# A hybrid diffusion step: fixed homes for six expert weight chunks, an opening with fewer modulation chunks, and key products computed once per tile

## What was changed

1. **Fixed homes.** Chunks 0 to 2 of a turn lie in the three ring slots, chunks 3 to 5 in buffers that are idle by then (xt joined with gla_in, s_gla, the back of qkvp, a part of proj). A chunk is loaded for the next turn when PE has done the same chunk of this turn. The first turn's six chunks are all issued ahead of the job list. The buffer gla_in becomes the back of xt_gla, and the back half of s_gla is zeroed again at the start of layer 1.
2. **Opening.** Four modulation chunks of layer 0 come first, and their 16 columns are added as mod_first; the other eight stand at eight later places (two more before the products dk and dv). The constant table is issued after the second q, k, v chunk, and PE waits for it and for the parameters only after those products. POOL issues the convolution taps first and the other parameters once the fourth modulation chunk has landed.
3. **Key products.** qk and kk are computed once per tile (tile 0 in batch 0, tiles 1 and 2 in batch 1); ScalarE copies them into the buffer gate, and VectorE reads them there. brow and POOL's product for it go: beta enters lt as a per-row scalar, in four operations per direction. Beta leaves the right-hand side of the solve and is put on its result and on the tail decay.
4. **gate_rows(l, 0)** moves behind the last branch product.
5. **Row index.** slots_in, the scatter matrix and the second pick come ahead of the job list.

The diff, cut to its core:

```diff
+MOD_LATE = (range(4, 12), range(6, 12))
...
+        def expert_part(l, j, u):
+            half = CHUNK_W // 2
+            if j < RING:
+                at = (dense_end[l] + j) % RING * CHUNK_W + u * half
+                return ring[:, at:at + half]
+            return ((xt_gla[:, 2 * half:3 * half], s_gla[:, :]), (qkvp[:, 1536:1536 + half], xt_gla[:, 0:half]),
+                    (xt_gla[:, half:2 * half], proj[:, 0:half]))[j - RING][u]
...
-                    for j in range(6):
+                    for j in range(4):
                         mod_rows(0, j)
                         mod_columns(0, j)
...
-                pe.wait_ge(sem(f"params{l}_in"), 16 * 7)
+                pe.wait_ge(sem("taps_in"), 16 * DEPTH)
...
-                gate_rows(l, 0)
-                mod_rows(l, 6)
+                mod_rows_at(l, 0)
...
                         pe.matmul(ps[:, :], c("ones"), gd(d, "y"), start=True, stop=True).then_inc(ready, 1)
-                        ps, ready = take(pe, ("brow", n))
-                        pe.matmul(ps[:, :], c("ones"), gd(d, "m"), start=True, stop=True).then_inc(ready, 1)
-                        ps, ready = take(pe, ("qk", n))
+                    for t in ((0,), (1, 2), ())[p]:
+                        ps, ready = take(pe, ("qk", l, t))
                         heads(ps, k_t, q_t, ready)
-                        ps, ready = take(pe, ("kk", n))
+                        ps, ready = take(pe, ("kk", l, t))
                         heads(ps, k_t, k_t, ready)
...
+                for i, name in ((6, "dk"), (7, "dv")):
+                    mod_columns_at(l, i)
+                    mod_rows_at(l, i)
...
                     chunk_end["branch", l, s] = ("branch", l, s, T - 1, 1)
+                gate_rows(l, 0)
...
-                    pe.wait_ge(sem(f"expert_chunk{j % RING}_in"), q * 64 + 32 * (j // RING + 1))
+                    pe.wait_ge(sem(f"expert_chunk{j}_in"), (q + 1) * 32)
...
-                if j == 0:
+                if j == 1:
+                    sp.wait_ge(sem("expert_gate_full"), q + 1)
+                elif j == 3:
                     sp.wait_ge(sem("expert_up_full"), q + 1)
-                elif j == 1:
+                elif j == 4:
                     sp.wait_ge(sem("expert_down_used"), q + 1)
-                elif j == 2:
+                elif j == 5:
                     sp.wait_ge(sem("expert_out_full"), q * 2 + 2)
-                elif j == 4:
-                    sp.wait_ge(sem("expert_gate_full"), q + 1)
                 else:
-                    sp.wait_ge(sem("expert_chunk_used"), q * 2 + (1 if j == 3 else 2))
+                    sp.wait_ge(sem("expert_chunk_used"), q * 2 + (1 if j == 0 else 2))
...
+                sp.wait_ge(sem("branch_normed"), l * 3 + 2)
+                sp.wait_ge(sem("gla_out"), 64 * (l + 1))
+                for u in range(2):
+                    load_part(l, 3, u, u)
                 for j in range(RING):
                     reusable(dense_end[l] - RING + j)
-                    load_pair(l, j, (0, 1))
+                    for u in range(2):
+                        load_part(l, j, u, u)
+                    if j == 0:
+                        full(sp, ("branch", l, 2, T - 1, 1))
+                        load_part(l, 4, 0, 0)
+                full(sp, ("htok", l, T - 1, 1))
+                load_part(l, 4, 1, 1)
+                load_part(l, 5, 0, 0)
+                sp.wait_ge(sem("rows_out"), 16 * T * (l + 1))
+                load_part(l, 5, 1, 1)
...
-                        pair_used(j, n if j < RING else n + 1)
-                        load_pair(l, j, experts)
+                        pair_used(j, n)
+                        for u in range(2):
+                            load_part(l, j, u, experts[u])
...
+            pool.wait_ge(slot_in[0], 32)
...
                         act.activation(gd(d, "dt"), gd(d, "dt"), ACT.Exp).then_inc(sem("dt_exp"), 1)
+                        for t in (((0,), ()), ((1,), (2,)), ((), ()))[p][d]:
+                            for name in ("qk", "kk"):
+                                ps, free = full(act, (name, l, t))
+                                act.activation(scores(t, name), ps[:, :], ACT.Copy).then_inc(free, 1)
...
-                        dve.tensor_tensor(gd(d, "a"), psq[:, :], gd(d, "dt"), ALU.mult).then_inc(freeq, 1)
-                        dve.tensor_tensor(gd(d, "lt"), psk[:, :], gd(d, "dt"), ALU.mult).then_inc(freek, 1)
-                        dve.tensor_tensor(gd(d, "lt"), psb[:, :], gd(d, "lt"), ALU.mult).then_inc(freeb, 1)
+                        drained(dve, ("kk", l, t))
+                        for h in range(H):
+                            ins = dve.scalar_tensor_tensor(out=gd(d, "lt", h), in0=scores(t, "kk")[:, h * P:(h + 1) * P],
+                                                           scalar=col(BETA + at + h, 1), in1=gd(d, "dt", h), op0=ALU.mult, op1=ALU.mult)
+                        ins.then_inc(sem("lower_set"), 1)
+                        drained(dve, ("qk", l, t))
+                        dve.tensor_tensor(gd(d, "a"), scores(t, "qk"), gd(d, "dt"), ALU.mult).then_inc(sem("intra_set"), 1)
...
                 pick(before, (0, 1), (0, 0))
+                slots_in(before + l)
+                slots_kept(before, first=True)
+                back_set(before)
+                pick(before + 1, (2, 3), (0, 0))
...
                     .then_inc(sem("jobs_listed"), 1)
                 turns = turns_of(dve, l)
-                slots_in(before + l)
-                slots_kept(before, first=True)
-                back_set(before)
-                pick(before + 1, (2, 3), (0, 0))
```

More of the change, by code:

```diff
@@ L274, in gd, with scores @@
             return u_gdn[:, at:at + W5] if h is None else u_gdn[:, at + h * P:at + (h + 1) * P]
+        def scores(t, name):
+            at = (max(t - 1, 0) * 2 + ("qk", "kk").index(name)) * W5
+            return gate[:, at:at + W5]
         def square(m):
@@ L1322, in mod_rows_in, with mod_rows_in_at @@
                 act.activation(mrow[:, :], ps[:, :], ACT.Copy).then_inc(free, 1)
+            def mod_rows_in_at(l, i):
+                if i < len(MOD_LATE[l]):
+                    mod_rows_in(l, MOD_LATE[l][i])
             for l in range(DEPTH):
                 if l == 0:
-                    for j in range(6):
+                    for j in range(4):
                         mod_rows_in(0, j)
```

163 lines of the change are left out of this document (90 added, 73 removed).

## What the kernel has to compute

```
u = x * (1 + scale1) + shift1                         # six modulation vectors from w_mod
qkv, z, ..., merge_logit = split(u @ w_in)
o_gdn  = gated DeltaNet, forward and backward, on q, k, v   (short conv, unit norm)
o_gla  = gated linear attention, forward and backward
o_diff = differential softmax attention
x = layernorm(ALPHA*x + gate1 * (sum_b sigmoid(merge_b) * (o_b @ w_branch_b)) @ w_out)
h = x * (1 + scale2) + shift2
f = top-2 of 16 experts: (silu(h @ w_gate) * (h @ w_up)) @ w_down
x = layernorm(ALPHA*x + gate2 * f)
```

```
lower   = strict((beta * k) @ k.T * exp(gc_i - gc_j))
a_intra = (q @ k.T) * exp(gc_i - gc_j)
v_new   = (lower + I)^-1 @ (beta * (v - exp(gc) * (k @ S)))
```

## Baseline

| | us |
|---|---|
| median of 3 runs | 2302.38 (2296.13 to 2306.19) |
| profiled execution, whole | 2298.83 |
| its span | 2297.0 |
| TensorE busy | 2063.2 (90%) |
| VectorE, ScalarE, POOL busy | 814.4, 445.9, 238.2 |

### Profiler output for the unedited kernel

One profiled execution on the slowest core, in us unless ns is written; L12 is line 12 of the kernel. 1 busy time (PEld: TensorE's weight loads), 2 busy tenths in 40 slices (PEclk: granted clock), 3 DMA queues, 4 the chain that ended last, 5 costly groups with the idle time before them and its releaser, 6 DMA issues.

```text
span 2297.0 us, 23638 instructions
## 1 busy us (share of the span) xinstructions
PE 2063.2 (90%) x8828; PEld 1097.3 (48%) x8828; DVE 814.4 (35%) x1652; ACT 445.9 (19%) x839; POOL 238.2 (10%) x249
## 2 busy tenths in 40 slices
PE   3999999998999958999799999998899995899995
PEld 1548775544444443333254777554444453333331
DVE  0434565526011341221553466452501143212225
ACT  0132114123100131111123211412300121101111
POOL 3013341000000000000001334100000000000000
PEclk8999999999999969999999999999999997999998
DMA  9422204145333239999812220413123325999994
GB/s 313 142 99 89 74 15 148 50 155 166 110 110 110 76 126 408 419 421 422 350 57 96 78 74 15 147 51 119 30 98 110 110 92 207 414 417 421 420 421 167
DMA packets 109343, 421.71 MB, mean 184 GB/s; under 512 B 6626, under 2 KB 6946, under 8 KB 78416
## 3 DMA queue, kind: packets, MB, share of 16 engines
q1 hardware_dynamic: 100976, 393.66, 44.8%
q0 software_dynamic: 8288, 26.97, 3.5%
HBM read 413.26 MB, written 7.34 MB: 183 GB/s over the span
## 4 chain that ended last, share of the span: by engine, by line
PE 72%; DMA 13%; DVE 8%; ACT 4%; issue 2%; SPq 1%; POOL 0%; DVEq 0%; POOLq 0%; ACTq 0%
PE bank L408 22%; DMA ring<-in_exp_w_up 10%; PE bank L560 9%; PE bank L929 7%; PE bank L512 5%; PE bank L841 5%; PE bank L950 5%; PE bank L576 4%; PE bank L964 2%; DMA ring<-in_w_mod 2%; PE bank L446 2%; DVE shared L2006 1%; PE bank L738 1%; PE bank L748 1%; PE bank L794 1%
## 5 line engine op out<-in xcount | busy, mean ns | idle before, releaser
L408 PE MATMUL bank<-ring,xt 128*128 128x512 f32 x1248 | 542.0, 595 | 5.8 <-ACT shared L1492 2.7
L408 PEld LDWEIGHTS bank<-ring,xt 128*128 128x128 f32 x1248 | 236.4, 190 | 305.1 <-issue 302.7
L929 PE MATMUL bank<-ring,shared 128*64 128x512 f32 x1280 | 299.5, 607 | 43.9 <-DMA ring<-in_exp_w_up 27.2
L929 PEld LDWEIGHTS bank<-ring,shared 128*64 128x64 f32 x1280 | 109.4, 139 | 215.0 <-issue 121.7
L560 PE MATMUL bank<-shared 128*128 128x128 f32 x1408 | 171.4, 279 | 1.6 <-ACT shared L1389 1.5
L560 PEld LDWEIGHTS bank<-shared 128*128 128x128 f32 x1408 | 164.9, 191 | 13.0 <-issue 5.9
L2006 DVE TENSOR_TENSOR shared<-shared,bank 128x512 f32<-128x512 f32 x20 | 21.2, 1062 | 383.3 <-PE bank L929 383.3
L950 PE MATMUL bank<-ring,shared 128*64 128x512 f32 x640 | 141.9, 595 | 1.5 <-ACT shared L1522 1.5
L512 PE MATMUL bank<-xt,ring 128*128 128x384 f32 x384 | 124.3, 486 | 2.1 <-DVE xt L1587 2.1
L841 PE MATMUL bank<-ring,qkvp 128*128 128x512 f32 x288 | 124.7, 592 | 0.0
L1196 POOL TENSOR_TENSOR shared<-shared,cst 128x512 f32<-128x512 f32 x84 | 107.6, 1298 | 135.4 <-DVE shared L1693 72.9
(11 more groups left out here) (350 smaller groups left out, 2156.5 us busy)
## 6 DMA issues: line engine op xcount, KB each, us to landing
ring<-in_exp_w_gate SPq DMA_DIRECT2D x80, 1024.0 KB, 7.5
ring<-in_exp_w_up SPq DMA_DIRECT2D x80, 1024.0 KB, 9.8
ring<-in_exp_w_down SPq DMA_DIRECT2D x80, 1024.0 KB, 10.2
ring<-in_w_in SPq DMA_DIRECT2D x32, 2048.0 KB, 9.9
ring<-in_w_mod SPq DMA_DIRECT2D x24, 2048.0 KB, 8.1
ring<-in_w_branch SPq DMA_DIRECT2D x6, 2048.0 KB, 7.6
ring<-in_w_out SPq DMA_DIRECT2D x4, 2048.0 KB, 7.9
token_rows<-shared POOLq DMA_DIRECT2D x6, 512.0 KB, 2.9
```

The costliest lines, as they stand in the source:

```text
L408: mm = pe.matmul(ps[:, 0:width], xtv[:, k, t * P:(t + 1) * P], w_of(k), start=(k == 0), stop=(k == KC - 1))
L929: mm = pe.matmul(ps[u * SLOTS:(u + 1) * SLOTS, :], xg[:, at:at + SLOTS], w[:, u, k, :], start=(part == k == 0), stop=(part == 1 and k == 3))
```

## Measured

The edit saved 3.9% of the run time.

The changed kernel takes 2211.28 us (median of 4 executions, 2206.29 to 2214.66), the kernel before 2300.99 in the same series. The ratio is 0.9608, with a 95% interval of 0.9579 to 0.9637: 3.9% faster. The forecast was 2203, 4.2% faster, with a range of 2186 to 2240; of its cases, the forecast is the one that came. The profiled execution takes 2212.25, with a span of 2210.1, 86.9 less than before.

A forecast was written before the change was run, and what follows sets the result against it. It took TensorE to bound most of the kernel, weight transfers the opening and expert loop. -30.7 + 5.3 - 18.4 - 7.2 - 45 = -96 from 2298.8 gave 2203 us, range 2186 to 2240.

The forecast's parts named there:

- Opening: Before the q products: chunks and x land at 29.2, work of 10.7 behind stays; start 39.9 against 70.6, -30.7 us.
- the good end: Start of the q products: gain taken as 30.7 us, between 15.6 at 250 GB/s and 32 with less start latency.
- Two chunks in the body: Two more modulation chunks in the body have no DMA wait to hide in: 1.85 + 0.79 each, +5.3 us.
- the bound of 9: Two modulation chunks moved into the body: +9 us if the opening's 3.58 were the price of each.
- DeltaNet: Both layers: beta rows and key products removed save 21 us, 1.3 per layer taken back for third-batch waits; -18.4.
- The third rival: DeltaNet: VectorE's chain, held up by POOL, is no longer covered; waits for inv_start take all 18.4; 2221 us, chance 0.12.
- Gate rows: They leave the DeltaNet's entry (5.69) and add 2.1 ahead of the transposes of mix; both layers -7.2 us.
- Experts: Expert loops: three more chunks loaded early (15.5) and earlier row index (5.4), 22.5 per layer taken; -45 us for both.
- the forecast bound of 23: Layer 0's expert loop: gain at most eight turns x 2.2 + 5.4 = 23 us, since then TensorE is the limit.
- the first rival: Expert loop: transfers stop being the limit, all 43.9 of waits go, turn near 28.8; 54.7 saved, 2193 us, chance 0.10.
- The second: Expert loop: the preload buys nothing, only the row indices' 10.8 us remain in place of 45; 2237 us, chance 0.10.
- rival 4: DeltaNet: new waits drop TensorE's clock to 1.2 GHz; 30% there eats the gain, 40% gives 2331 us; chance 0.04.

The follow-up runs named there:

- second profile: The changed kernel without any edit, measured and profiled again in the last rounds: 2212.03 us, ratio 0.9617 to the kernel before.

## Looking back

### Why the prediction was right, and where its terms were off

**Opening** (-30.7, measured -26.7). The four chunks and x were expected at 29.2 and came at 31.00 (30.58 in the second profile). Most of what failed is the step that the work between "stays": behind the last chunk's arrival lay 12.9 in the first profile and 9.5 in the second, not 10.7. The transposes alone take 5.38 or 2.84, at a granted clock of 0.50 or 1.00. In the second profile the wait ahead of the chunk was the longer one (5.17 against 2.65), and the low stretch began and ended earlier; what sets its place is not shown. So the term is good to some 4 us only, and the 40.12 of the second profile, so near the forecast 39.9, is two errors that cancel. The choice near the good end, because POOL's loads are held back, was right and is shown: 255 against 393 GB/s with and without them.

**Two chunks in the body** (+5.3). +6.2 in layer 0, and 7.7 against the run with six chunks first. The price was right and the bound of 9 was not needed: both chunks took 1.92, at the upper level, with 0.95 each for their columns and one wait of 0.54, 6.3 in all.

**DeltaNet** (-18.4, measured -19.3). Shown: the key products cost what their row said, 5.36 a layer come back when they are computed twice. The beta rows were not put back by a run of their own; the 4.2 left of the 9.6 is theirs, less the new waits. The 1.3 taken back for the third batch was 1.19 in the trace, and the first batch has 0.19. The third rival fell: the transposes wait 1.4 a layer in all, not 9. Its mechanism is there, on a small scale: VectorE's new operation with both inputs in SBUF kept its 0.68 beside POOL, and POOL's took longer. VectorE's and then POOL's timeline in the first batch:

```profile
160.19 0.68 DVE L1765 TENSOR_TENSOR shared<-gate,shared 128x512 f32<-128x512 f32 x1
...
166.84 1.74 DVE L1769 TENSOR_TENSOR shared<-cst,shared 128x512 f32<-128x512 f32 x1 [1.16 <-POOL shared L1243]
```

```profile
160.35 1.66 POOL L1243 TENSOR_TENSOR shared<-shared,cst 128x512 f32<-128x512 f32 x1 [12.51 <-DVE shared L1761]
...
164.56 3.48 POOL L1243 TENSOR_TENSOR shared<-shared,cst 128x512 f32<-128x512 f32 x2 [2.55 <-DVE shared L1761]
168.66 1.27 POOL L1243 TENSOR_TENSOR shared<-shared,cst 128x512 f32<-128x512 f32 x1 [0.62 <-DVE shared L1769]
```

POOL's 1.66 is 0.4 over its 1.27, and the pair behind it takes 3.48 where the kernel before had 2.86. By the rule cited ahead (the Trainium skill, "SBUF — State Buffer", "Who interferes with whom") the second comer waits; at 160.35 that was POOL, which started 0.16 later, so the trace agrees with it. VectorE's L1769 still takes 1.74 beside POOL's pair, as L1697 did: the change took nothing off VectorE and added to POOL. The pair is on the chain to the transposes, for L1769 waits 1.16 for it: from the pair's start to L1769 are 2.28 now and were 1.68.

**Gate rows** (-7.2, measured -3.6). This is the mis-sized term: 5.69 was taken as the price of 16 products, while 3.73 stood for the same products in the earlier trace rows. The difference is the clock behind the weak norm products and gate sums, and it stays with whatever comes next: the modulation chunk's 3.64. The run with this part alone shows it in both layers; that the clock falls behind these products is borne out by the run with the z products spread among them, where it stood at 1.00 and the chunk took 1.92. "With the wait filled they add 2.1" was right (1.9).

**Experts** (-45, measured -43.5). The early loads are worth 30.2 and the row index 10.8 by the runs that undo them, 41.0 of the 43.5; the rest is within what loops differ from one execution to the next (7 in one case). In layer 0, 17.7 + 5.6 = 23.3 is the forecast bound of 23 by its number, not by its reason: TensorE was the limit in four turns of 28.6 only, and its late turns of 31.1 wait for transfers again. So what ended the gain is the head start of three chunks, in both layers. (The bound also took 2.2 a turn; 43.9 of waits in 18 turns are 2.4, and the turn of 28.6 is 2.5 under 31.1.) Layer 1 gave 20.2, a little under the 20.9 "at least". The 3.2 of start latency did not come. The prediction's sign for the first rival, a turn near 28.8, did come, for those four turns; it was a bad sign, because the forecast's own head start brings it too. What tells the two apart is that the turns went back to 31.1, that the loop still moves 420 GB/s, and that 18.8 of the waits stayed; so the first rival fell. The second fell with the run without early loads.

**Clock** (rival 4). The DeltaNet stayed at 1.00 with waits of up to 1.2, so the rival fell where it was placed. Elsewhere the clock took back some of what the change gave: up to 4 in the opening, 2 a layer ahead of the DeltaNet. The prediction read 1.00 for the opening before, too; that stretch has no clock record, and its chunks took 3.58 and 3.48, about twice the 1.85 of the earlier trace rows. That much of the opening ran at the lower level was the hint that its term missed. The other signs came: q products at 43.88 and 40.12, layer 0's DeltaNet 9.6 shorter at 1.00, no wait over 0.4 between the q, k, v products and z, and the first expert matmul 5.6 and 5.5 earlier behind the slots.

### What to carry to other kernels

Price an operation that is removed by what the row behind it will cost, not by its own row alone: if it ran at the lower clock, part of its time stays with the next row (5.69 went, and the chunk behind rose from 1.92 to 3.64). Where a loop is bound by transfers, more buffers are worth the bytes that can be moved before it starts, here 15.6 and 14.7 us for three 2 MB chunks, and no more: five turns used them up. Count them against the shadow that is there to load in. And keep many small loads out of a stretch that waits for large ones.

### What the runs showed that was not expected

- A DMA share of 1.03 went with 255 GB/s and one of 1.05 with 393: the share does not tell how many bytes move.
- The same opening differs by 3 to 4 us between executions of one kernel (43.88 and 40.12; 70.61 and 67.34 in the run with the gate rows moved). Most of the first difference and nearly half of the second are the x transposes: 5.38 and 2.84 at a granted clock of 0.50 and 1.00, 4.28 and 2.84 at 0.65 and 1.00.
- A few idle products hold the clock over a wait (3.64 became 1.92), but must begin inside it: a queue that waits for a bank first runs them afterwards, and 28 of them took 8.15 us there.
